# A different order of the slots in an expert's gather and scatter

## The chip, the cores and the metric

One core of a Trainium2 chip runs the whole program. The metric is the device time of one execution in microseconds (us). The kernel before takes 888.71 us (median of 3 runs, 884.56 to 888.96).

## The reference

One layer of a streaming encoder on 512 new prompt rows (with 16 meta rows ahead of them) and 32 sample rows of width 1024: a stick-breaking attention and a sparse attention side by side, gates, an output projection, and then a mixture of experts. Only the mixture matters here. There are 4 groups of 8 experts. Each of the 544 rows takes its best group and in it its two best experts, so 1088 (row, expert) pairs are computed in all, 34 for an expert on average:

```
gi = top-1 of softmax(xt @ w_group); ei = top-2 of the group's 8 logits; ew = softmax(ev) * gp
y = sum over the two experts of  ew * ((silu(xt @ w_gate[e]) * (xt @ w_up[e])) @ w_down[e])
```

w_gate and w_up are 1024 x 256 an expert and w_down 256 x 1024, all float32: 3 MB of weights an expert, 32 experts.

## The kernel before

Attention, the gates and the output projection run first. In the output projection (`output_part`, `routed`, `places`, `entries` on TensorE; `choices`, `row_ids`, `slots` on VectorE) each row's two experts are found, and each pair gets a rank among the pairs of its expert (0, 1, 2, ... in the order in which the rows are routed). An expert has `CAP` = 64 slots; a rank over 63 would go to a spare block that is not needed on these inputs.

The experts then run one after the other, 32 turns in the order `TURN`. Of each turn:

- A gather (GpSimd, L1893, an indirect DMA with the index column `idx_x[:, expert]`) brings the rows of the expert. A row of 4 KB is fetched as two halves of 2 KB: partition p of 128 holds half p // 64 of the row that stands in place p % 64. The gather of turn n + 2 is issued as soon as TensorE has turned the rows of turn n.
- TensorE turns the rows (L1387), multiplies by gate and up (L1394, 32 matmuls), turns the hidden rows (L1400) and multiplies by down (L1405, 8 matmuls, one turn later); ScalarE applies silu (L1708) and copies the results (L1715), VectorE multiplies (L2353).
- A scatter (GpSimd, L1897, an indirect DMA with `idx_y[:, expert]`) writes the 128 half rows of results to `y_d` in HBM, to a first area or a second by which of the row's two experts this is.
- SyncE loads the weights from its own queue: gate and up, 1 MB each (L717), and down in two pieces of 512 KB (L721), into 7 places used in turn. A load is issued when TensorE has finished with what lay in its place 7 turns before.

A place without a row has an index past the bounds (`NO_ROW`), for which the indirect DMA moves no row: the copied bytes are those of the ranks in use alone.

After the last loads SyncE brings back `h_d` (L772) and the first area of `y_d` (L787), and, when the last scatter has landed, the second area (L791); VectorE adds them up (L2378), and the results go out (L795).

What decides in which of the 64 places a rank stands is one constant, `spread` (columns `K_SPREAD` of the constants): `spread[m]` is the rank that place m holds. `slots` compares it with each pair's rank to build the selection matrix from which TensorE makes the index columns, and the spare blocks use it in the same way. Places 0 to 7 hold, in the kernel before, the ranks 0, 62, 34, 28, 4, 58, 38, 24; each aligned group of four places holds one rank of 0 to 15, one of 16 to 31, one of 32 to 47 and one of 48 to 63.

Of the kernel before, what the change touches and what calls it, by code (L numbers as in the profile page):

```python
# [24 lines left out]
P = 128  # L25
# [45 lines left out]
K_ID, K_NTRI, K_NONE, K_STRI, K_GSUM, K_COS, K_SIN, K_IOTA, K_THR, K_RID, K_SPREAD, K_YROW = (  # L71
    0, 128, 256, 384, 512, 640, 1024, 1408, 1472, 1480, 1490, 1618)
# [3 lines left out]
def constants():  # L76

    c = np.zeros((P, K_COLS), np.float32)
    i = np.arange(P)
    c[:, K_ID:K_ID + P] = np.eye(P)  # L80
    c[:, K_NTRI:K_NTRI + P] = -(i[:, None] >= i[None, :]).astype(np.float32)
    c[:, K_NONE:K_NONE + P] = -1.0
    c[:, K_STRI:K_STRI + P] = (i[:, None] < i[None, :])
    freqs = (10000.0 ** (-np.arange(HALF) / HALF)).astype(np.float32)
    c[:, K_GSUM:K_GSUM + P] = (i[:, None] % DEC == i[None, :] % DEC)
    for t in range(NT + 1):
        if t < NT - 1:
            pos = N_META + P * t + i
        elif t == NT - 1:
            pos = np.where(i < DEC, PAST + i, i - DEC)  # L90
        else:
            pos = PAST + i % DEC
        ang = (pos.astype(np.float32)[:, None] * freqs[None, :].astype(np.float32)).astype(np.float64)
        c[:, K_COS + t * HD:K_COS + (t + 1) * HD] = np.concatenate([np.cos(ang), np.cos(ang)], 1)
        c[:, K_SIN + t * HD:K_SIN + (t + 1) * HD] = np.concatenate([-np.sin(ang), np.sin(ang)], 1)
    for n, t in enumerate(ORDER):
        for choice in range(2):
            c[:TOK[t], K_RID + choice * NT + n] = 2 * (TOFF[t] + i[:TOK[t]]) + HI_ROWS * choice - NO_ROW
    c[:, K_IOTA:K_IOTA + CAP] = np.arange(CAP)


    m = np.arange(P) % CAP
    run = (m // 16 - m % 16) % 4
    c[:, K_SPREAD:K_SPREAD + P] = 16 * run + np.where(run % 2, 15 - m % 16, m % 16)
    c[:, K_YROW] = NO_ROW + i // CAP
    c[:, K_THR:K_THR + 8] = CAP * (1 + np.arange(8))
    return c
# [2322 lines left out]
```

How the kernel before makes its waits and increments, by code:

```python
        def load_chunk(eng, n):  # L566
            before = held_by.get(n)
            if before in gd_used:
                eng.wait_ge(gd_ready, gd_used[before])
            elif before is not None:
                eng.wait_ge(pj_ready, pj_used[before])
            v = chunk_at[n]
# [25 lines left out]
        def chunk_arrived(eng, n):  # L598
            eng.wait_ge(chunk_in[n], 32 if n in (1, 9) else 16)
# [14 lines left out]
        def pj_wait_free(eng, n):  # L614
            if n >= 4:
                who = PJ[n - 4]
                eng.wait_ge(pj_free_act if who == "act" else pj_free_dve, emptied(PJ, who, n - 4))
# [6 lines left out]
        def tr_wait_free(eng, n):  # L624
            before = n - (4 if n < 14 else 2)
            if before >= 0:
                who = TR[before]
                eng.wait_ge(tr_free_act if who == "act" else tr_free_dve, emptied(TR, who, before))
# [7 lines left out]
        @block.sync  # L636
# [37 lines left out]
                    sp.dma_start(dst_prompt[0:N_META, :], src[DEC:DEC + N_META]).then_inc(keys_out, 16)  # L674
            load_chunk(sp, 3)
            for t in range(NT):
                sp.wait_ge(small_rows, t + 1)
                for b in range(2):
                    store_rows(kd[:, t, b, 0, :], out["dk_p"][:, b, :], out["dk_s"][:, b, :], t)
# [3 lines left out]
                sp.dma_start(iwp[DEC * b:DEC * (b + 1), :], iws[0:DEC, NT - 1, 2 * b:2 * b + 2]).then_inc(iwp_in, 16)  # L685
            sp.wait_ge(dvm_zero, 1)
            for u in range(2):
# [3 lines left out]
            load_chunk(sp, 5)  # L692
            for t in range(NT):
                sp.wait_ge(sv_rows, t + 1)
                if t < NT - 1:
```

## Time and profile before

| what | us |
|---|---|
| median of 3 runs | 888.71 |
| the profiled execution | 888.71 |
| its span, first to last instruction | 887.0 |
| TensorE busy | 813.4 |
| GpSimd busy | 166.0 |
| a gather on GpSimd (32 of them), mean | 1.017 |
| a scatter on GpSimd (32 of them), mean | 1.018 |

The turns of the experts fill the span from about 636 us to 866 us. Queue q1 carries what SyncE issues, queue q0 what GpSimd issues, gathers and scatters among it; both run on the core's same 16 DMA engines. In all of the execution q0 carries 6672 packets with 14.06 MB, q1 48208 packets with 149.86 MB. How to read it: a share of the DMA is a mean over the 16 engines, so 1.0 says that all 16 are moving packets all of the time (the packets' times are measured one by one, and their sum can come out a little over 1).

### The profile page before, as it was taken

How to read it: one execution, taken by the hardware profiler on the slowest of the kernel's cores; microseconds unless marked ns; L12 is line 12 of the kernel's file. 1: busy time of each engine (PE TensorE's matmuls, PEld its weight loads, DVE VectorE, ACT ScalarE, POOL GpSimd, SP SyncE). 2: the span in 40 equal slices, each digit the busy share in tenths (PEclk: the TensorE clock that was granted, in tenths of full speed). 3: DMA queues.
4: the chain of work that ended last, by engine and by line, in shares of the span. 5: the costliest groups of instructions: out<-in, count | busy, mean ns of one | idle time of the engine just before them, and what ended most of it. 6: DMA issues, size and time to landing. Idle time of an engine off the chain costs nothing.

```text
span 887.0 us, 11403 instructions
## 1 busy us (share of the span) xinstructions
PE 813.4 (92%) x4409; PEld 496.1 (56%) x4409; DVE 322.7 (36%) x885; ACT 224.6 (25%) x467; POOL 166.0 (19%) x226
## 2 busy tenths in 40 slices
PE   5999999999999999899999999999499999988790
PEld 3455444588665766576676676455355555545440
DVE  4222565999544442122232335443611000000005
ACT  3021233011233333233333360211212122221110
POOL 2224450000231321200000001100223333322210
PEclk9999999999999999999999999999699999999995
DMA  8622120313200200120304059613799999999998
GB/s 268 177 96 89 40 96 1 109 39 142 100 1 1 95 1 1 41 62 1 142 1 96 1 214 412 261 56 142 273 418 412 416 412 416 414 414 415 414 411 327
DMA packets 54934, 164.65 MB, mean 186 GB/s; under 512 B 13920, under 2 KB 16192, under 8 KB 46688
## 3 DMA queue, kind: packets, MB, share of 16 engines
q1 hardware_dynamic: 48208, 149.86, 44.6%
q0 software_dynamic: 6672, 14.06, 4.2%
q8 instruction: 35, 0.57, 0.3%
q14 instruction: 19, 0.16, 0.1%
HBM read 153.65 MB, written 18.08 MB: 194 GB/s over the span
## 4 chain that ended last, share of the span: by engine, by line
PE 72%; SPq 8%; DMA 8%; DVE 4%; POOL 3%; ACT 2%; issue 2%; POOLq 0%; DVEq 0%; ACTq 0%
PE quad L821 18%; PE pair L1152 9%; PE quad L1287 6%; PE pair L1015 5%; PE pair L1394 4%; PE quad L1394 4%; SPq L721 4%; PE quad L889 3%; DMA arena<-in_w_up 3%; SPq L717 2%; PE quad L1109 2%; DMA arena<-y_d 2%; PE pair L811 2%; PE quad L1405 2%; PE pair L1405 2%
## 5 line engine op out<-in xcount | busy, mean ns | idle before, releaser
L821 PE MATMUL quad<-ring_w,xnT 128*128 128x512 f32 (+1 forms) x192 | 79.3, 553 | 0.0
L1015 PE MATMUL pair<-xnT,ring_w 128*128 128x272 f32 x256 | 71.7, 416 | 0.9 <-POOLq L1842 0.9
L1152 PE MATMUL pair<-xnT,ring_w 128*128 128x272 f32 x256 | 65.8, 403 | 0.0
L821 PE MATMUL quad<-xnT,ring_w 128*128 128x280 f32 (+1 forms) x256 | 60.6, 396 | 0.0
L1015 PEld LDWEIGHTS pair<-xnT,ring_w 128*128 128x128 f32 x256 | 47.3, 196 | 17.2 <-issue 7.9
L2133 DVE CUSTOM_DVE_ANT_0 arena<-quad,arena 128x528 f32<-128x528 f32 (+4 forms) x34 | 17.7, 521 | 103.9 <-PE quad L1207 60.9
L1152 PEld LDWEIGHTS pair<-xnT,ring_w 128*128 128x128 f32 x256 | 46.5, 189 | 15.3 <-issue 6.9
L821 PEld LDWEIGHTS quad<-xnT,ring_w 128*128 128x128 f32 x256 | 48.2, 190 | 11.3 <-issue 0.8
L1893 POOL DMA_INDIRECT ring_w<-xn_d,idx_x x32 | 32.5, 1017 | 109.3 <-PE pair L1387 53.3
L821 PEld LDWEIGHTS quad<-ring_w,xnT 128*128 128x128 f32 x192 | 34.3, 189 | 31.7 <-issue 26.0
L1394 PE MATMUL quad<-arena,ring_w 128*64 128x256 f32 x384 | 47.2, 401 | 5.0 <-DMA arena<-in_w_up 4.3
L1394 PE MATMUL pair<-arena,ring_w 128*64 128x256 f32 x384 | 45.8, 393 | 4.5 <-DMA arena<-in_w_up 4.2
L2065 DVE MAX8 small<-arena 128x8 f32<-128x544 f32 (+4 forms) x81 | 45.0, 555 | 2.2
L1897 POOL DMA_INDIRECT y_d<-ring_w,idx_y x32 | 32.6, 1018 | 65.3 <-ACT ring_w L1715 63.5
L2067 DVE MATCH_REPLACE8 arena<-small,arena 128x544 f32<-128x544 f32 (+4 forms) x81 | 43.5, 538 | 0.0
L1394 PEld LDWEIGHTS quad<-arena,ring_w 128*64 128x64 f32 x384 | 29.5, 144 | 19.2 <-issue 6.0
L1394 PEld LDWEIGHTS pair<-arena,ring_w 128*64 128x64 f32 x384 | 28.8, 140 | 17.7 <-issue 4.7
L2092 DVE TENSOR_SCALAR arena<-quad 128x288 f32<-128x288 f32 (+6 forms) x22 | 16.0, 727 | 58.3 <-issue 39.6
L1152 PE MATMUL pair<-hreg,ring_w 128*128 128x272 f32 x128 | 33.0, 404 | 1.9 <-ACT arena L1621 1.8
L889 PE MATMUL quad<-ring_w,xnT 128*128 128x512 f32 x64 | 31.2, 639 | 2.7 <-DMA ring_w<-in_w_in 2.7
L1633 ACT ACTIVATE arena<-arena,small 128x528 f32<-128x528 f32 (+4 forms) x34 | 19.6, 577 | 51.1 <-DVEq L2137 51.1
L1287 PE MATMUL quad<-xnT,arena 128*128 128x512 f32 x64 | 30.8, 605 | 0.0
(274 smaller groups left out, 1207.8 us busy)
## 6 DMA issues: line engine op xcount, KB each, us to landing
arena<-in_w_gate SPq DMA_DIRECT2D x24, 1024.0 KB
arena<-in_w_up SPq DMA_DIRECT2D x24, 1024.0 KB
arena<-in_w_down SPq DMA_DIRECT2D x40, 512.0 KB
ring_w<-in_w_in SPq DMA_DIRECT2D x8, 2048.0 KB, 8.4
ring_w<-in_w_down SPq DMA_DIRECT2D x20, 512.0 KB
xnT<-in_w_gate SPq DMA_DIRECT2D x4, 1024.0 KB
xnT<-in_w_up SPq DMA_DIRECT2D x4, 1024.0 KB
hreg<-in_w_gate SPq DMA_DIRECT2D x4, 1024.0 KB
```

The lines of the kernel that those rows point to most:

```text
L721: sp.dma_start(moe_dn[slot][j], wd[:, bass.ds(e * 2 + j, 1), :].rearrange("p o c -> p (o c)"))\
L821: last = nc.tensor.matmul(o, l, r, start=i == 0, stop=i == len(mms) - 1)
L889: last = nc.tensor.matmul(bank[t], xT[:, k, N_META + P * t:N_META + P * (t + 1)], chunk8(0)[:, k, :], start=k == 0, stop=k == KT - 1)
L1015: last = nc.tensor.matmul(bank[6 + job % 2][:, 0:hi - lo], chunk8(6 + cb // 4)[:, k, c0:c0 + P], xT[:, k, lo:hi], start=k == 0, stop=k == ...
L1152: last = nc.tensor.matmul(bank[6 + job % 2][:, 0:hi - lo], w[:, k, c0:c0 + P], rhs[:, k, lo:hi], start=k == 0, stop=k == kt - 1)
L1287: last = nc.tensor.matmul(bank[n % 4], merged[:, k, c0:c0 + P], chunk8(12 + c)[:, k, :], start=k == 0, stop=k == KT - 1)
L1394: last = nc.tensor.matmul(bank[4 * q + 1][64 * f:64 * f + 64, 0:256].rearrange("p (g c) -> p g c", g=2), xgT[:, q, k % 4, k // 4, :], wv[: ...
L1405: last = nc.tensor.matmul(bank[4 * q + 3][64 * c:64 * c + 64, :], hidT[:, q, 64 * f:64 * f + 64], moe_dn[slot][f][:, 512 * c:512 * (c + 1) ...
L1893: pool.indirect_dma_start(Xg[:, q, :], None, xn2_half, bass.IndirectOffsetOnAxis(ap=rows, axis=0), bounds_check=2 * NTOK - 1, oob_is_err=F ...
L1897: pool.indirect_dma_start(y_d, bass.IndirectOffsetOnAxis(ap=rows, axis=0), Yb[:, q, :], None, bounds_check=HI_ROWS + 2 * NTOK - 1, oob_is_ ...
L2065: link(nc.vector.max(top8, v))
L2067: link(nc.vector.match_replace(v, top8, v, TAKEN))
```

## The change

One constant is computed by another formula. The rank in place m was given by a pattern of four runs of 16, and is now `m % 8 * 8 + m // 8`: places 0 to 7 hold the ranks 0, 8, 16, 24, 32, 40, 48, 56, places 8 to 15 the ranks 1, 9, 17, 25, 33, 41, 49, 57, and so on. No instruction is added, removed or moved.

```diff
-
     m = np.arange(P) % CAP
-    run = (m // 16 - m % 16) % 4
-    c[:, K_SPREAD:K_SPREAD + P] = 16 * run + np.where(run % 2, 15 - m % 16, m % 16)
+    c[:, K_SPREAD:K_SPREAD + P] = m % 8 * 8 + m // 8
     c[:, K_YROW] = NO_ROW + i // CAP
```

## Rows read from the trace of the kernel before

**Rows 1.** The page: span, and busy tenths in 40 equal slices.

```profile
span 887.0 us, 11403 instructions
...
PE   5999999999999999899999999999499999988790
...
DMA  8622120313200200120304059613799999999998
```

**Rows 2.** The chain of waits in order of time: start us, us, what.

```profile
748.96 1.87 PE pair L1405 x8
...
756.34 6.09 SPq L721
...
765.61 24.64 DMA arena<-in_w_up
...
857.06 17.29 DMA arena<-y_d
...
874.44 1.30 DVE hreg L2378
```

**Rows 3.** Busy time by stretch: window, length, engines, clock, DMA share, GB/s.

```profile
640.00:660.00 20.00, 18.95 (x163) 11.38 (x164) 5.97 (x25) 3.82 (x8) 4.03 (x4) 0.91 0.94 378
...
680.00:700.00 20.00, 20.00 (x140) 10.51 (x140) 1.90 (x7) 4.82 (x10) 6.34 (x7) 1.00 1.02 416
...
820.00:840.00 20.00, 15.33 (x102) 8.33 (x100) 1.66 (x6) 4.14 (x8) 5.30 (x6) 1.00 1.02 414
```

**Rows 4.** SyncE's queue in order of time: start us, us, what it issued.

```profile
658.58 0.33 SPq L717 DMA_DIRECT2D arena<-in_w_gate  x1
658.95 0.44 SPq L717 DMA_DIRECT2D arena<-in_w_up  x1
661.13 0.80 SPq L721 DMA_DIRECT2D arena<-in_w_down  x2
...
722.18 7.41 SPq L721 DMA_DIRECT2D arena<-in_w_down  x2
```

**Rows 5.** TensorE's instructions around 790 us, with the idle time before them.

```profile
783.07 3.67 PE L1394 MATMUL quad<-arena,ring_w 128*64 128x256 f32 x32
...
790.38 3.67 PE L1394 MATMUL pair<-arena,ring_w 128*64 128x256 f32 x32 [0.84 <-DMA arena<-in_w_up]
...
799.51 0.87 PE L1394 MATMUL quad<-arena,ring_w 128*64 128x256 f32 x6 [2.64 <-DMA arena<-in_w_up]
```

**Rows 6.** DMA queues in 660 to 855 us: packets, MB, share of 16 engines.

```profile
DMA packets 17842, 80.79 MB, mean 414 GB/s; under 512 B 3186, under 2 KB 3186, under 8 KB 11916
...
q1 hardware_dynamic: 13371, 72.89, 91.1%
q0 software_dynamic: 4458, 7.71, 10.6%
```

**Rows 7.** DMA queues in 638.8 to 640 us, the second gather alone.

```profile
DMA packets 80, 0.17 MB, mean 140 GB/s; under 512 B 24, under 2 KB 24, under 8 KB 80
...
q0 software_dynamic: 80, 0.17, 48.5%
```

**Rows 8.** DMA queues in 651.585 to 652.045 us, the fourth gather's first packets.

```profile
DMA packets 32, 0.17 MB, mean 374 GB/s; under 512 B 0, under 2 KB 0, under 8 KB 17
...
q0 software_dynamic: 17, 0.05, 27.1%
```

**Rows 9.** DMA queues in 734.66 to 735.14 us, the 17th gather's first packets.

```profile
DMA packets 35, 0.19 MB, mean 401 GB/s; under 512 B 0, under 2 KB 0, under 8 KB 18
...
q0 software_dynamic: 18, 0.05, 28.2%
```

**Rows 10.** GpSimd in order of time: the fourth and the 17th gather.

```profile
647.41 1.00 POOL L1893 DMA_INDIRECT ring_w<-xn_d,idx_x  x1 [5.43 <-PE pair L1387]
...
730.50 1.01 POOL L1893 DMA_INDIRECT ring_w<-xn_d,idx_x  x1 [2.85 <-PE quad L1387]
```

**Rows 11.** DMA queues in 651.5 to 655 us, the fourth gather whole.

```profile
DMA packets 258, 1.45 MB, mean 413 GB/s; under 512 B 49, under 2 KB 49, under 8 KB 99
...
q0 software_dynamic: 80, 0.14, 10.9%
```

**Rows 12.** Line L1893 (the gathers): who waited for it: us, times.

```profile
  PE quad L1387: 6.3, 1
```

**Rows 13.** DMA queues in 863 to 875 us.

```profile
DMA packets 1163, 3.93 MB, mean 328 GB/s; under 512 B 172, under 2 KB 172, under 8 KB 1163
...
q1 hardware_dynamic: 1003, 3.58, 87.0%
q0 software_dynamic: 160, 0.35, 7.5%
```

## The prediction

> **What bounds the kernel now.** I read the two strips of the page first [rows 1]. TensorE is busy nearly everywhere (nines), so it looks like the bound; but in the last quarter of the span, where the experts run, the DMA strip is all nines too, and one of the two must be the later. The busy time by stretch [rows 3] sharpens this: from 680 to 700 us TensorE is busy for 20.00 of 20 us with a DMA share of 1.02, and from 820 to 840 us only for 15.33 of 20 us, the DMA share still 1.02 at 414 GB/s. TensorE has fallen behind its weights by then. Its own rows say when: the first wait on `in_w_up` is at 790.38 us (0.84 us), the next at 799.51 us (2.64 us) [rows 5].
>
> The chain of waits agrees: TensorE's work up to the middle of the stretch (748.96 us), then SyncE's issues (756.34 us, 6.09 us long), a load of `in_w_up` that takes 24.64 us from issue, and at the end 17.29 us for a load from `y_d` and VectorE's sums [rows 2]. A load of 1 MB takes 24.64 us because much is queued ahead of it. SyncE's rows show the same from the issuing side: two issues of down weights take 0.80 us at 661.13 us and 7.41 us at 722.18 us [rows 4]; the queue takes no more until something leaves it.
>
> The two rates explain it. The fourth gather is issued at 647.41 us and the 17th at 730.50 us [rows 10]: 13 turns in 83.09 us, TensorE's pace of 6.39 us a turn. A turn's bytes are 3.146 MB of weights and 34 rows of 4 KB gathered and 34 scattered (0.279 MB), 3.42 MB; at 414 GB/s [rows 6] that is 8.27 us. Seven places of weights give TensorE a start, the DMA eats it up, and from some 790 us on the end of the experts is the end of the DMA's work. From 645 us on that work has no hole, so whatever is added to it anywhere in that stretch moves the end, though TensorE is the visible bound in its first half.
>
> **What the change moves.** No instruction comes or goes; the two engines' work that reads `spread` (a compare, a selection matmul) has the same shapes and costs 0. On GpSimd a gather or scatter still covers 128 partitions. What moves is which partitions carry rows, and so, it may be, which DMA engines.
>
> How do partitions go to packets? The second gather stands alone: 80 packets, 24 of them under 512 bytes [rows 7]. Its expert has 41 rows (the reference's routing on its inputs, counted; the counts of the 32 experts run from 21 to 49 and sum to 1088). 80 is 64 and 16: a packet for each two of 128 partitions, and one closing packet from each of 16 engines. Small ones are then 16 closings and 8 packets without a row. By the code's old order, pairing neighbours (0 with 1, 2 with 3) at 41 ranks leaves exactly 8 pairs empty; pairing partitions 2, 4, 8 or 16 apart leaves 0, 22, 16 or 6. So a packet is two neighbours, and an engine has four of them.
>
> Which four? Two kinds of grouping are natural: eight partitions in a row, or four in a row and the four that lie 32 further. The old order tells them apart by who starts with an empty pair. For the fourth gather (35 rows) two of sixteen engines would start with one if each had eight in a row, for the 17th (32 rows) four; with the split fours, none in either. The trace has 17 packets of queue q0 at the start of the fourth gather with none of any queue under 512 bytes [rows 8], and 18 at the start of the 17th [rows 9]. That speaks clearly for the split fours. (Dealing pairs, or fours, round over the 16 engines would start with three or four empties in each; refuted by the same rows, and it would give the new order a hottest engine of 256 or 250 rows, as bad as what follows.)
>
> The Trainium skill, "DMA: Bandwidth & Descriptors", section "The descriptor swizzle", states this grouping for a plain 128-partition transfer: engine = 8 * (p >> 6) + ((p >> 2) & 7). By that rule the trace of these indirect transfers agrees, with its 17 and 18 first packets of which none is empty.
>
> Now the loads, in half rows of 2 KB. Old: each aligned four of places holds one rank of every run of 16, so with 34 rows each engine has 4 or 5 of the 68. New: places 0 to 3 hold ranks 0, 8, 16, 24 and places 4 to 7 ranks 32, 40, 48, 56, so ranks under 32 all stand in even fours. Eight engines (four for each half) carry 8 half rows each, the other eight 0 or 1. Summed over the 32 experts' counts the hottest engine had 151 half rows per direction and gets 246; the mean is 1088 x 2 / 16 = 136, and the coldest gets 21. Gather and scatter together: 2 x (246 - 151) = 190 more on the hottest engine. The first two gathers (34 and 41 rows) fall ahead of the full stretch [rows 7] and take 5 of the 190 out: 185.
>
> The price of 2 KB. In 660 to 855 us, q1 has 0.911 x 16 x 195 us = 2842 engine-us for 72.89 MB: 80 ns for 2048 bytes. q0 has 0.106 x 16 x 195 = 331 engine-us for 7.71 MB (3765 half rows): 88 ns, its small packets included [rows 6]. The lone gather has 0.485 x 16 x 1.2 us = 9.3 us for 82 half rows: 114 ns [rows 7], the upper end. I take 80, because the added rows enter packets that exist anyway: four and a closing one an engine, before and after. 185 x 80 ns = 14.8 us.
>
> All of this is on the path. A weights load counts as landed when its slowest engine is through, and the loads use all engines alike (a mean share of 1.02 leaves none out), so the stretch takes the hottest engine's time while the cold ones run dry. Bounds: idle time of before that a hot engine can use is 6% of 640 to 660 us (1.2 us, [rows 3]) and some 0.7 us of 863 to 875 us (shares 0.870 and 0.075 [rows 13]), giving 12.9 us; if the end of before was set by an average engine and not by the one with 151, and a half row costs 88 ns, it is (220 - 7) x 88 ns = 18.7 us. At 114 ns the 185 would be 21.1 us.
>
> Sum: 887.0 + 14.8 = 901.8 us of span; the profiled execution's time is 1.7 us over its span (888.71), which is also the median of the runs: 903.5 us.
>
> **The rivals.** (a) Not slower: the engine has eight partitions in a row. The new order is even there (hottest engine 151 half rows against 146 in the old one; 2 x 5 x 80 ns = 0.8 us), so the time stays within 0.5%: 889.5 us. It decides on the one fact of which four packets an engine has; for it speaks that it is the plainest grouping, against it the 35 first packets [rows 8, 9]. In the same case full pairs and empty pairs replace mixed ones, which changes no bytes.
>
> (b) The limit belongs to the 16 engines together (the memory), not to each. Then hot engines use what the cold ones leave, and little is lost: between 888.7 and half the sum, 896 us. Against it: with 6% of the engines' time idle the rate is 378 GB/s at a share of 0.94, 402 for a full share, and 416 at 1.02, 408 for a full share [rows 3]; an engine goes no faster when others rest. The Trainium skill, in the same page's section "Where 436 GB/s comes from", puts an HBM side of about 358 GB/s per core ahead of the 435 of the ports for loads from HBM, by which no engine would be the limit; this trace moves 414 GB/s, over that figure, so here the measurement decides against it.
>
> (c) Slower than the sum: the gathers themselves come late. The fourth is issued at 647.41 us [rows 10], starts at 651.6 us and is through by 655 us with its 80 packets [rows 11], 7.6 us at most; it is wanted two turns after its issue, 12.8 us, or over 16 us when the DMA sets the pace. Before, TensorE waited once for a gather, the first [rows 12]. A hot engine's four full packets each alternate with a packet of weights as now, so I expect under 1 us more of 5 us to spare. If they did come late, each us over costs 1 us a turn: with 1 us in 30 turns, 933 us.
>
> **How the numbers follow.** The forecast has 0.86, (a) 0.05, (b) 0.07, (c) 0.02. The forecast's own range is 901 to 908 us; for 8 in 10 I take 897 to 909, toward (b) below and a dearer half row above, since runs of before spread over 4.4 us themselves. What this kernel's measurement can tell from no change is about 0.5%, 4.4 us. Slower by over that: the forecast, (c), and half of (b), 0.91; within: (a) and most of the rest of (b), 0.08; faster 0.01.
>
> **What the profile after would show.** The DMA share in 680 to 840 us falls from 1.02 to about 0.965 (a turn of 8.27 us becomes 8.27 + 14.8 / 31 = 8.75 us, the work is the same) and the rate to some 392 GB/s, while q0's bytes and packets stay; TensorE's first wait on weights comes before 790 us; the long issues of SyncE grow; the last gate matmuls start some 14 us later; the stretch before 636 us stays as it is. The number of q0's packets under 512 bytes grows, as more pairs are empty. I am wrong if the share stays at 1.02 with a changed time, if the time is unchanged (a), or if the share falls and the rate does not (b).

## The result, and the profile after

The change makes the kernel slower: 899.57 us (median of 4 runs, 899.02 to 901.11) against 887.56 us for the kernel before (4 runs, 884.56 to 888.96), a ratio of 1.0155 with a 95% interval of 1.0129 to 1.0181, or +12.0 us by the medians. (The ratio takes in all 13 runs of the change on record, and comes to +13.8 us, +11.4 to +16.1.) Forecast were 903.5 us: the time lies in the wide range of 897 to 909 us, and 1.4 us below the forecast's own range of 901 to 908. Of the 3.9 us that are missing, 1.15 lie in the base: the 888.71 us that the sum started from are above the median of 887.56. The profiled execution has a span of 898.5 us against 887.0 us.

The page of the kernel after, its span and the three lines that answer to [rows 1], with the line of all packets:

```profile
span 898.5 us, 11403 instructions
...
PE   5999999999999999899999999997699999887780
...
DMA  8622120303200200302104099216899999999997
GB/s 270 170 94 88 40 94 1 130 21 135 99 1 1 94 1 1 101 1 93 49 6 89 1 380 407 98 70 228 350 415 414 414 407 379 396 393 380 393 347 281
DMA packets 54934, 164.65 MB, mean 183 GB/s; under 512 B 14676, under 2 KB 16948, under 8 KB 46688
```

The instructions, packets and megabytes are the same. The DMA strip still has nines to the end, but the line under it tells what they are worth: in the kernel before it reads 411 to 418 GB/s from 643 us to the end of the experts, here it falls to 379 to 396 from 741 us on, before the middle of the experts' stretch. Packets under 512 bytes are 756 more than before (13920 there). The neighbour rule of the prediction gives exactly that: over the 32 experts the new order leaves 834 pairs of neighbours empty and the old one 456, and 2 x 378 is 756.

Where the time went is seen at the two ends of the experts' stretch. TensorE in order of time (start, us, line, tiles, and the idle time before), the first gate matmuls and the last ones; first the kernel before:

```profile
640.89 4.42 PE L1394 MATMUL quad<-arena,ring_w 128*64 128x256 f32 x26 [0.69 <-ACT ring_w L1704]
...
856.66 3.67 PE L1394 MATMUL pair<-arena,ring_w 128*64 128x256 f32 x32 [1.52 <-DMA arena<-in_w_up]
```

and the kernel after, with its first wait on weights between them:

```profile
638.63 5.31 PE L1392 MATMUL quad<-arena,ring_w 128*64 128x256 f32 x32 [0.69 <-ACT ring_w L1702]
...
764.32 5.36 PE L1392 MATMUL pair<-xnT,ring_w 128*64 128x256 f32 x32 [2.44 <-DMA xnT<-in_w_up]
...
869.23 3.67 PE L1392 MATMUL pair<-arena,ring_w 128*64 128x256 f32 x32 [1.60 <-DMA arena<-in_w_up]
```

From the first start to the last start (below: the stretch) it is 856.66 - 640.89 = 215.8 us before and 869.23 - 638.63 = 230.6 us after: +14.8 us. The span grew by 11.5 us only, because the experts began 2.3 us earlier in this execution and what follows the last start took 1.1 us less (29.3 us against 30.3). The early start is put down to chance: the eleventh run, below, has the kernel before starting at 636.84 us.

Busy time by stretch of the kernel after (the columns of [rows 3]):

```profile
680.00:700.00 20.00, 20.00 (x145) 10.67 (x143) 1.74 (x6) 4.42 (x9) 6.85 (x7) 1.00 1.02 415
...
720.00:740.00 20.00, 20.00 (x142) 10.54 (x139) 1.73 (x6) 4.52 (x10) 6.08 (x6) 1.00 1.02 407
740.00:760.00 20.00, 20.00 (x141) 10.71 (x142) 2.03 (x7) 4.79 (x11) 6.09 (x6) 1.00 0.99 386
760.00:780.00 20.00, 16.53 (x99) 9.12 (x95) 1.45 (x5) 3.93 (x8) 5.07 (x5) 0.91 1.00 388
...
820.00:840.00 20.00, 15.55 (x98) 8.92 (x99) 1.45 (x5) 3.60 (x8) 4.06 (x4) 0.91 0.96 374
```

Until 720 us the DMA is as full as before, 415 GB/s. The loss begins between 720 and 740 us (407 GB/s, where the kernel before has 414) and is whole from 740 us on (386, where it has 416). TensorE, which still works through its start of seven places there, is busy for 20.00 of 20 us up to 760 us and hides the moment; its first wait on weights comes at 764.32 us instead of 790.38 us [rows 5].

SyncE's queue hardly tells the two kernels apart. Its longest issue of weights in the kernel before is not the one of [rows 4] but

```profile
790.52 7.93 SPq L721 DMA_DIRECT2D ring_w<-in_w_down  x2
```

and in the kernel after

```profile
745.78 8.40 SPq L719 DMA_DIRECT2D ring_w<-in_w_down  x2
...
835.01 8.27 SPq L719 DMA_DIRECT2D arena<-in_w_down  x2
```

The single engines are seen in another record of the trace, the landings. Each load reports 16 times to its semaphore (the counter on which TensorE waits), so the two loads of w_down of one turn report 32 times; a few reports are missing in some traces. In the kernel before, the reports of one turn come within 3.6 us of each other around 666 us and within 5.6 us at most later. In the kernel after they part into two groups of 16: eight engines are early and eight late. From the first report to the last it is 6.6 us around 666 us, 12.8 us at 703 us and 20.1 us at 748 us; from there on it stays at 17.7 to 21.3 us, with a gap of 10 to 15 us between the groups in which no engine reports. (The second profile of the change, in the first experiment, has the same: 20.1 us at 748 us and 20.9 us at most.) So the eight engines with few rows run ahead by some 20 us, and about where their lead stops growing the rate falls. What holds the lead at 20 us, SyncE's queue or the seven places, no run shows.

The gathers are in time, as the view of their line says (us from issue to landing, and who waited for them):

```profile
  PE quad L1385: 6.4, 1
...
DMA to landing us min/median/max: 3.5/6.9/8.2
```

8.2 us at most, of the 12.8 us that two of TensorE's turns leave, and TensorE waits for the first gather alone, as in [rows 12].

### The profile page after: what moved, and what is told of

Its sections match the earlier page's. It is cut to its first block, busy times and chain, and to the rows that moved or that the text cites. A ratio compares the mean times of both kernels' runs of the same rounds, so it can differ in the third digit from the quotient of the medians.

```text
span 898.5 us, 11403 instructions
## 1 busy us (share of the span) xinstructions
PE 816.2 (91%) x4409; PEld 498.4 (55%) x4409; DVE 322.4 (36%) x885; ACT 224.6 (25%) x467; POOL 165.9 (18%) x226
## 4 chain that ended last, share of the span: by engine, by line
PE 71%; DMA 11%; SPq 6%; DVE 4%; POOL 3%; ACT 2%; issue 2%; POOLq 0%; DVEq 0%; ACTq 0%
PE quad L819 18%; PE pair L1150 9%; PE quad L1285 6%; DMA arena<-in_w_up 5%; PE pair L1013 5%; PE pair L1392 4%; PE quad L1392 4%; PE quad L887 3%; SPq L719 3%; PE quad L1403 2%; SPq L715 2%; PE pair L809 2%; PE quad L1107 2%; DMA arena<-y_d 2%; PE pair L1403 2%
## 5 line engine op out<-in xcount | busy, mean ns | idle before, releaser
L1013 PE MATMUL pair<-xnT,ring_w 128*128 128x272 f32 x256 | 68.9, 404 | 0.9 <-POOLq L1840 0.9
L1150 PE MATMUL pair<-xnT,ring_w 128*128 128x272 f32 x256 | 65.8, 403 | 0.0
L1392 PE MATMUL pair<-arena,ring_w 128*64 128x256 f32 x384 | 49.1, 413 | 10.4 <-DMA arena<-in_w_up 10.2
L2131 DVE CUSTOM_DVE_ANT_0 arena<-quad,arena 128x528 f32<-128x528 f32 (+4 forms) x34 | 17.7, 520 | 103.9 <-PE quad L1205 60.9
L1392 PEld LDWEIGHTS pair<-arena,ring_w 128*64 128x64 f32 x384 | 31.3, 149 | 24.6 <-issue 12.1
L2351 DVE TENSOR_TENSOR cst<-cst,pair 128x128 f32<-128x128 f32 x16 | 4.6, 288 | 78.8 <-ACT cst L1706 78.8
L1631 ACT ACTIVATE arena<-arena,small 128x528 f32<-128x528 f32 (+4 forms) x34 | 19.6, 577 | 51.1 <-DVEq L2135 51.1
## 6 DMA issues: line engine op xcount, KB each, us to landing
arena<-in_w_down SPq DMA_DIRECT2D x40, 512.0 KB, 13.9
```

What stands on the lines that cost most here:

```text
L1013: last = nc.tensor.matmul(bank[6 + job % 2][:, 0:hi - lo], chunk8(6 + cb // 4)[:, k, c0:c0 + P], xT[:, k, lo:hi], start=k == 0, stop=k == ...
L1150: last = nc.tensor.matmul(bank[6 + job % 2][:, 0:hi - lo], w[:, k, c0:c0 + P], rhs[:, k, lo:hi], start=k == 0, stop=k == kt - 1)
L1392: last = nc.tensor.matmul(bank[4 * q + 1][64 * f:64 * f + 64, 0:256].rearrange("p (g c) -> p g c", g=2), xgT[:, q, k % 4, k // 4, :], wv[: ...
```

## The experiments

Times are against the kernel before on the same chip and in the same rounds. "Hottest" is the largest number of half rows that an engine carries per direction over the 32 experts, by the split fours (four places in a row and the four that lie 32 further). In all orders the sum is the same, 136 for each engine on average. The diffs replace the one line of `spread`; where a list is long, its beginning stands.

**1. The change once more.** No edit.

> The changed kernel once more, against the kernel before on one chip, for a closer number. Theory A (each DMA engine is a limit of its own; an engine serves four places in a row and the four that lie 32 further; 95 half rows more for gather and as many for scatter on the hottest engine) says +14.8 us in the stretch of the experts, in which the two profiles agree (215.8 us from the first gate matmul to the last wait before, 230.6 us after: +14.8). The median moved by 12.0 us only. If the rest of 2.8 us is chance in the parts ahead of that stretch, five rounds give +13 to +16; if it belongs to the change (a shorter tail), they give +11 to +13 again.

Measured: 900.6 us against 887.06, +13.5 us, ratio 1.0167 (1.0145 to 1.0189, which is +12.9 to +16.8 us); the stretch is 230.6 us again. Two samples of the change, +12.0 and +13.5 by the medians, lie below the 14.8 of the stretch, but the intervals of both ratios hold it. The tail behind the last start is 29.8 us here, 29.3 in the first profile, against 30.3 us twice in the kernel before: 0.5 to 1.1 us of the cost may be given back there. For the rest no cause is shown; the start of the experts moves by 4 us by itself.

**2. Places in order of rank.**

```diff
-    c[:, K_SPREAD:K_SPREAD + P] = m % 8 * 8 + m // 8
+    c[:, K_SPREAD:K_SPREAD + P] = m
```

> Place m holds rank m. Theory A: with 34 rows the eight engines of a half have 4 or up to 6 of them; the hottest engine has 198 half rows per direction over the 32 experts against 151 in the kernel before: 2 x 47 x 80 ns = +7.5 us (range 5 to 9). Theory B (an engine serves eight places in a row): its hottest engine has 256 against 146: 2 x 110 x 80 ns = +17.6 us. Theory C (the engines share one limit): within 1 us of before.

Measured: 891.67 us, +4.6 us, ratio 1.0062 (1.0042 to 1.0082). First and last gate matmuls:

```profile
640.80 4.42 PE L1393 MATMUL quad<-arena,ring_w 128*64 128x256 f32 x24 [0.69 <-ACT ring_w L1703]
...
862.51 3.67 PE L1393 MATMUL pair<-arena,ring_w 128*64 128x256 f32 x32
```

The stretch is 221.7 us, +5.9, in theory A's range of 5 to 9 and below its 7.5; the time by the medians is just under that range. Eight places in a row for an engine would have made this the worst order of all (256). It is far better than the change, so the split fours stand. In 800 to 840 us its rate is still 415 GB/s: here the cost is paid at the very end.

**3. One hot engine of each half.** The first engine (places 0 to 3 and 32 to 35) has ranks 0 to 7, the other seven are even.

```diff
+    c[:, K_SPREAD:K_SPREAD + P] = np.array([0, 1, 2, 3, 8, 15, 23, 35, 9, 16, ...])[m]
```

> One engine of each half (the first) holds ranks 0 to 7, all always in use; the ranks of the other seven are dealt evenly. Hottest 256 half rows per direction, the others 118 or 119. Theory A: 2 x 105 x 80 ns = +16.8 us (range 13 to 18), no less than the change, though only two engines of 16 are hot. Theory C: the other fourteen have room, so that at most a fraction is lost: under +3 us.

Measured: 899.97 us, +12.9 us, ratio 1.0158 (1.0135 to 1.0181). First and last gate matmuls:

```profile
638.65 5.64 PE L1393 MATMUL quad<-arena,ring_w 128*64 128x256 f32 x32 [0.69 <-ACT ring_w L1703]
...
868.33 3.67 PE L1393 MATMUL pair<-arena,ring_w 128*64 128x256 f32 x32 [0.15 <-DMA arena<-in_w_up]
```

The stretch is 229.7 us. Two hot engines of 16 cost nearly what eight cost in the change, though fourteen engines have less to do than before. A limit that the engines share is refuted by this. (Theory A's +16.8 us is too high, the time of +12.9 just under its range and the stretch of +13.9 in it.) The landings show the two engines: of the 32 reports of a turn the last 4, two engines with two loads each, come 7 us after all others around 748 us and 14 us after them at 871 us. The lead of the cold engines grows more slowly than in the change and reaches 19.6 us only at 837 us; in step with it the rate is 413 GB/s still in 800 to 820 us and 393 in 820 to 840.

**4. A level order.** Ranks dealt so that each engine has 134 to 139.

```diff
+    c[:, K_SPREAD:K_SPREAD + P] = np.array([0, 8, 16, 27, 1, 9, 17, 28, 2, 10, ...])[m]
```

> Ranks dealt so that every engine has 134 to 139 half rows per direction (before: 130 to 151), with 828 empty and 956 full pairs of neighbours (the change has 834 and 962, the kernel before 456 and 584). Theory A: 2 x (139 - 151) x 80 ns = -1.9 us. A theory D, by which full and empty pairs are what costs and not the engines' loads, says +12 us as for the change. Theory B has its hottest engine at 246: +16 us.

Measured: 886.91 us, -0.15 us, ratio 1.0004 (0.9991 to 1.0018); the stretch is 216.6 us, 0.8 longer. It has nearly as many full and empty pairs as the change (its page counts 14664 packets under 512 bytes) and none of its cost: theory D is out. The gain of 1.9 us did not come either, and lies outside the interval (-0.8 to +1.6 us). The 32 reports of a turn come within 5.2 us at most here (5.6 in this order's second profile), against 5.6 and 5.4 in the two of the kernel before: evening out the rows did not bring the engines together.

**5 and 6. Another engine hot.** As the third, with the ranks 0 to 7 in places 12 to 15 and 44 to 47 (the fourth engine), or 28 to 31 and 60 to 63 (the eighth).

> As the kernel with one hot engine, but the hot one is the fourth of each half (places 12 to 15 and 44 to 47), with 256 half rows per direction. From the first gate matmul to the last one's start the kernel before has 215.8 us, places in order of rank (first engine 198) 221.7 us, the first engine hot (256) 229.7 us, level 216.6 us, the change 230.6 us. The first engine's two points give 69 ns a half row ((229.7 - 221.7) / (2 x 58)), and by that slope it would set the end only from 155 on: not the 151 of before. Theory E (an engine has its own point from which it decides, since some are slower than others by themselves, those late in the half above all): the stretch is 230 to 231 us here. Theory A as first told (all engines alike): 229.7 us again, within 0.4.

> The eighth engine of each half hot (places 28 to 31 and 60 to 63), 256 half rows. Theory E: this engine is slow by itself and set the end before with its 130 half rows: 215.8 + 2 x (256 - 130) x 69 ns = 233.2 us of stretch, and +17 us of time. Theory A: 229.7 us and +13 us, as with the first engine.

Measured: 903.06 us, +16.8 us, ratio 1.0196 (1.0162 to 1.0229), a stretch of 231.7 us; and 900.19 us, +13.9 us, ratio 1.0153 (1.0123 to 1.0183), a stretch of 230.1 us. The fourth engine, at 231.7 us, lies above both theories (230 to 231 by E, 229.7 by A); the eighth has 230.1 us as theory A says and not the 233.2 of theory E. Which engine is hot matters by 2 us (one profile of each), and the eighth did not set the end before. Theory E falls as the reason why the level order gained nothing.

**7 and 8. The old and the new order where the DMA is no bound.** Both kernels leave out loads of w_up and of the second half of w_down from the eighth turn on, the same edit in both; the results of the experts are not the reference's.

```diff
-                    load_gate_up(n % MS, TURN[n], gu_in[n % MS])
+                    load_gate_up(n % MS, TURN[n], gu_in[n % MS], False)
...
-                    for j in range(2):
-                        load_down((n - 1) % MS, TURN[n - 1], j, dn_in[(n - 1) % MS])
+                    load_down((n - 1) % MS, TURN[n - 1], 0, dn_in[(n - 1) % MS])
```

(and TensorE's waits count one load a turn in place of two).

> The kernel before with less to load: from the eighth turn on w_up and the second half of w_down are not loaded (what lies in the place is used again, so the experts' results are not the reference's). The bytes of a turn fall from 3.42 MB to 1.85 MB, 4.5 us at 414 GB/s, under TensorE's 6.4 us. Expected: TensorE sets the pace from first to last, 31 turns of 6.4 us, a stretch of 199 to 201 us, some 15 us less than before, and 868 to 874 us of time.

> The same loads left out, with the changed order of the slots. Theory A: a hot engine has 3.8 + 1.2 us of work in a turn of 6.4 us, so the cost of the change is gone: the same time as the light kernel with the old order, within 1.5 us. If the cost were the latency of a gather or scatter instead of the engines' total load, it would stay: +10 us or more.

Measured: 867.8 us (864.14 to 869.35) with the old order and 866.89 us (866.58 to 870.2) with the new: -0.9 us, no difference. The old order lies just under the 868 us that were expected. The stretches are 200.1 and 201.3 us; the 1.2 us between them lie in the first 32 gate matmuls, 5.32 us and 6.48 us. Busy time by stretch with the old order and then with the new, 800 to 840 us:

```profile
800.00:840.00 40.00, 40.00 (x282) 21.24 (x280) 3.77 (x13) 9.70 (x20) 11.17 (x11) 1.00 0.47 160
```

```profile
800.00:840.00 40.00, 40.00 (x281) 20.87 (x279) 3.77 (x13) 9.39 (x19) 11.00 (x11) 1.00 0.50 175
```

TensorE is busy throughout in both, the DMA half idle. The uneven order is as uneven here as in the change; its cost is gone with the bound. The kernel that it slows is one whose DMA engines have no time to spare.

**9. Half of the engines at 189 to 192.**

```diff
+    c[:, K_SPREAD:K_SPREAD + P] = np.array([0, 1, 2, 3, 24, 25, 32, 36, ...])[m]
```

> Half of the engines with 189 to 192 half rows per direction, the other half 67 to 94. So far the stretch has gone with the hottest engine (198: 221.7 us; 246: 230.6; 256: 229.7, 231.7 and 230.1 for the first, fourth and eighth engine) and hardly with which engine it is, so the theory of slow engines is out. Theory A with 73 ns a half row from 151 on: 215.8 + 2 x 41 x 0.073 = 221.8 us of stretch and +5 to +6 us of time. If the number of hot engines counted beside the hottest (a shared limit), eight hot ones here against one in the order-of-rank kernel would make it longer than its 221.7 us by over 1 us.

Measured: 893.51 us, +6.5 us, ratio 1.0079 (1.0052 to 1.0107), a stretch of 223.7 us. The hottest engine has 6 half rows less than in the second run and the stretch is 2.0 us longer, 1.9 above the 221.8 of theory A. So the hottest engine alone does not fix the stretch. The number of hot engines may be what counts: among eight, the slowest is later than among two (their last reports spread over 4.5 us here, over 2.3 us in the second run). But this is one profile against one, which engine is hot moves the stretch by 2 us too (runs 3, 5 and 6), and of the engines that are hot here only the first was tried alone.

**10. One engine of each half a little hot.** The order as built has 172 half rows on it, one less than the text below says, and 128 to 136 on the others.

> One engine of each half with 173 half rows, the others 129 to 136. Theory A with a straight line from 151 on: 2 x 22 x 0.073 = +3.2 us, a stretch of 219.0 us. Theory F (a floor: an average engine's work is the limit until the hottest lies well over it, since the level order gained nothing; the line through 198 and 256 of the first engine meets 215.8 us at 155): 2 x 18 x 0.069 = +2.5 us, 218.3 us. If the floor reached further, 216 us.

Measured: 887.99 us, +1.0 us, ratio 1.0019 (1.0000 to 1.0037). First and last gate matmuls:

```profile
637.41 4.99 PE L1393 MATMUL quad<-arena,ring_w 128*64 128x256 f32 x32 [0.69 <-ACT ring_w L1703]
...
855.78 3.67 PE L1393 MATMUL pair<-arena,ring_w 128*64 128x256 f32 x32
```

A stretch of 218.4 us, the 218.3 of theory F; the straight line's 219.0 is too near to be excluded.

**11 and 12. The kernel before and the level order, a second profile of each.**

> The kernel before once more, for its profile alone: how well the stretch repeats (215.8 us so far; the change gave 230.60 and 230.57) and whether the start of the experts, 640.9 us there and 638.1 to 640.8 us in the others, moves by itself. Expected: a stretch of 215.5 to 216.5 us, a start anywhere in 638 to 641 us.

> The level order once more, for its profile alone. If 216.55 us was chance and a line down to 139 holds, the stretch is 214.1 us (2 x 12 x 0.073 = 1.8 us less than before's). With a floor it is 215.5 to 216.8 us again.

The kernel before:

```profile
636.84 5.44 PE L1394 MATMUL quad<-arena,ring_w 128*64 128x256 f32 x32 [0.69 <-ACT ring_w L1704]
...
852.13 3.67 PE L1394 MATMUL pair<-arena,ring_w 128*64 128x256 f32 x32 [1.36 <-DMA arena<-in_w_up]
```

Its stretch is 215.3 us (215.8 in the first), its start 4 us earlier than in the first profile of the same kernel; both lie just outside what was expected. The level order:

```profile
638.84 5.76 PE L1393 MATMUL quad<-arena,ring_w 128*64 128x256 f32 x32 [0.69 <-ACT ring_w L1703]
...
855.20 3.67 PE L1393 MATMUL pair<-arena,ring_w 128*64 128x256 f32 x32
```

216.4 us (216.6 in the first). So the stretch repeats to 0.5 us where the whole time wanders by 4, and the level order's is 0.9 us longer than the old order's in the mean; the two profiles of each do not overlap.

All orders with the full loads together:

| order | hottest | engines near it, of 16 | stretch, us | time against before, us |
|---|---|---|---|---|
| level | 139 | 16 | 216.6, 216.4 | -0.2 |
| before | 151 | 2 | 215.8, 215.3 | 0 |
| a little hot | 172 | 2 | 218.4 | +1.0 |
| half at 189 to 192 | 192 | 8 | 223.7 | +6.5 |
| order of rank | 198 | 2 | 221.7 | +4.6 |
| the change | 246 | 8 | 230.6, 230.6 | +12.0, +13.5 |
| one hot: first, fourth, eighth | 256 | 2 | 229.7, 231.7, 230.1 | +12.9, +16.8, +13.9 |

No order here beats the kernel before.

## Why the prediction was right, and where it was not

**The bound.** Right, and the step that carried the rest: the pair with light loads shows that the cost exists only where the DMA is the bound, although TensorE is busy 20.00 of 20 us over the first half of the stretch.

**Partition to packet to engine.** Right. The 756 packets confirm the pairs of neighbours to the packet, the order of rank (+4.6 us where eight in a row asked for +17.6) confirms the split fours that were read from 17 and 18 first packets [rows 8, 9]. Rival (a) is out. The two groups of 16 reports in the kernel after, and the last 4 of 32 in the third run, show the eight and the two hot engines directly. The swizzle that the Trainium skill states for a plain transfer ("DMA: Bandwidth & Descriptors", section "The descriptor swizzle") holds for these indirect ones, in both directions as far as the sum of both can tell.

**The slowest engine decides.** Right in the main: with one hot engine of each half the stretch is 229.7 to 231.7 us, so rival (b) is out. Not the whole of it: eight hot engines took 2.0 us more than two at nearly the same height (223.7 us at 192 against 221.7 at 198). The sum had nothing for this, and whether it is the number of the engines or which ones they are is open.

**The price of a half row.** A little too high. The sum took 80 ns, half of a full packet of weights. The trace has the time of each packet: in 680 to 840 us of the kernel before, the median is 159 ns for 4096 bytes, 85 ns for 2052 (one half row and an empty place) and 9 ns for 8 (both places empty). A half row more in a packet that exists anyway is 74 to 76 ns. The stretches agree roughly. Along the orders with two hot engines it is (221.7 - 218.4) / (2 x 26) = 64 ns, then (230.5 - 221.7) / (2 x 58) = 76 ns to the mean of the three hottest; from the mean of before (215.5) to 172 it is 68 ns. These have an uncertainty of some 10 ns, as a stretch repeats to 0.5 us. The 88 ns of q0 as a whole [rows 6] and the 114 ns of the lone gather [rows 7] were no measure of it.

**The sum.** 14.8 us were forecast for the stretch and 14.8 were measured, or 15.1 against the mean of the two profiles of before. That is partly luck: 185 half rows at 75 ns are 13.9 us (13.0 at 70 ns), and about 1 us more, which no step named, makes up for the price that was too high.

**From the span to the time.** By the medians the time grew by 1.3 to 2.8 us less than the stretch; the intervals of the ratios (+11.4 to +16.1 and +12.9 to +16.8 us) hold the 14.8, so this is not shown to be more than chance. A tail that is 0.5 to 1.1 us shorter was not foreseen. The chain of the kernel after has the load from `y_d` at 16.51 us where before has 17.29 [rows 2]:

```profile
868.53 16.51 DMA arena<-y_d
```

**The base of the sum.** The step "the hottest engine of before, 151, sets its end" is not borne out: a level order with 139 does not make the stretch 1.8 us shorter but 0.9 us longer. Something else than the half rows holds the stretch at 215 to 217 us in both; a floor set by the average engine fits, and is not shown. What makes the level order a little slower than the old one stays open.

**What the profile would show.** The first wait is earlier, and q0's packets are unchanged and more of them small. The last gate matmuls start 12.6 us later, where some 14 were said. The long issues of SyncE grew by 0.5 us only (8.40 us against 7.93), which shows little. For 680 to 840 us a share of 0.965 and 392 GB/s were said; it is 1.00 and 397 GB/s, and not even: 1.02 and 415 GB/s until 720 us, then 0.96 to 1.02 and 374 to 401 GB/s from 740 us on. The cold engines have work queued and carry on until their lead is 20 us. That the share falls less than the rate lies in a few packets. The usual packet is no slower than before (8192 bytes in 309 ns in the median, 312 before), but 180 of 13972 packets take over 400 ns and up to 2.3 us, against 21 of 14683 before. Their time above the usual 310 ns makes 80 us, 0.03 of the share; without it the share is 0.97, as forecast, and 397 / 0.972 = 408 GB/s for a full share, as in the kernel before. That these packets hold an engine's wait for work is the likely reading; no run shows it.

**Rival (c)** did not occur: a gather lands 8.2 us after its issue at most.

## What to carry to other kernels

An indirect DMA puts fixed partitions on fixed engines, so where only some of the partitions carry rows, which ones they are is a matter of load balance: spread them over the groups of four (with the four 32 further), and count the hottest engine, not the mean. It matters only where the DMA is what ends last, which a TensorE that is busy 20.00 of 20 us can hide for a hundred microseconds. Once the hottest engine is within some 11% of the mean there (151 against 136), as before the change, evening them out further gained nothing; and to measure a change of a few microseconds, the length of the stretch it touches in two profiles (repeats to 0.5 us here) tells more than the whole time (wanders by 4 us).

## What the runs showed of the hardware that was not expected

- The engines of one transfer drift apart. With eight engines overloaded, the other eight finish their part of a load some 20 us earlier, and the DMA's rate stays at 415 GB/s until 720 us, while that lead grows. A share of 1.00 at 388 GB/s (760 to 840 us) is then no sign of slower packets: a few packets of up to 2.3 us make up for it.
- The three engines made hot one at a time differ by 2.0 us over the stretch (229.7, 230.1 and 231.7 us for 256 half rows each, one profile of each).
- TensorE's granted clock falls where TensorE waits for weights: in the kernel after it is 1.00 from 740 to 760 us and 0.91 in the mean from 760 to 780 us, where TensorE begins to wait (2.44 us), and 32 gate matmuls take 5.36 us there against 3.67 us elsewhere. It costs nothing here, since the weights of the next turn are later still: the next gate matmuls, at 772.94 us, wait 0.45 us for them.
